# SSD opening: decay sums and exponential moved ahead of the transposes, token tiles turned in the order of the chunk states, skip products behind the copies

### What is the reference?

```python
z, xbc, dt_raw, q, zf, v, og = jnp.split(proj, [...], axis=-1)
xbc = jax.nn.silu(dwconv(xbc, conv_w, conv_b))
xs, bm, cm = jnp.split(xbc, [...], axis=-1)
dt = jax.nn.softplus(dt_raw + dt_bias)
a_dt = dt * (-jnp.exp(a_log))
xdt = xs32[:, :, None] * dt[..., None]
y_f, fin_f = ssd_chunked(xdt[:, :, 0], a_dt[:, :, 0], bm32, cm32, s0[:, 0])
y_b, fin_b = ssd_chunked(flip(xdt[:, :, 1]), flip(a_dt[:, :, 1]), flip(bm32), flip(cm32), s0[:, 1])
y = y_f + flip(y_b) + d_skip * xs32
y_ssd = rms_norm(y * jax.nn.silu(z), ssd_g)
```

### Which lines change?

The four sum products and the exponential come first on their engines. TensorE then transposes B and only the first two x tiles; the other three are transposed behind the first, second and third state product. The x tiles are taken in the order in which the states use them (tiles 4, 0, 3, 1, 2), and each state waits for its own tile alone. ScalarE casts the next weight tile behind the first x copy, and makes the skip products behind all x copies, ahead of the next z tile. VectorE makes the low part of that weight tile at the second state, no longer ahead of the opening.

```diff
@@ -202,6 +202,8 @@
 HG_PAIRS = [(PROMPT_TT, PROMPT_TT), (0, 3), (1, 2), (2, 1), (3, 0)]
 
 SSD_STATES = [(0, PROMPT_TT), (1, PROMPT_TT), (0, 0), (1, 3), (0, 1), (1, 2), (0, 2), (1, 1)]
+
+SSD_TURNS = list(dict.fromkeys(_t for _, _t in SSD_STATES))
 
 SSD_UNITS = [(t, q) for t in (PROMPT_TT, 0, 1, 2, 3) for q in range(2)]
 
@@ -714,10 +716,6 @@
                 pe.wait_ge(dt_ready, 1)
                 j = 7 * g
                 tok = lambda t: slice(t * P, (t + 1) * P)
-                transposes(j, [bcT[:, 0, tok(t)] for t in range(4)])
-                transposes(j + 1, [bcT[:, 0, tok(4)]])
-                for t in range(TT):
-                    transposes(j + 2 + t, [xsT[:, i, tok(t)] for i in range(4)])
                 for d in range(2):
                     a = adt[:, :, d * 16 + HPG * g:d * 16 + HPG * (g + 1)]
                     for n, m in enumerate(((GT, LT)[d], ONES)):
@@ -725,6 +723,10 @@
                         last = nc.tensor.matmul(ps[:, 2, o:o + TT * HPG].rearrange("p (t h) -> p t h", t=TT),
                                                 cm[:, m, :], a, start=True, stop=True)
                 last.then_inc(dsum_ready, 1)
+                transposes(j, [bcT[:, 0, tok(t)] for t in range(4)])
+                transposes(j + 1, [bcT[:, 0, tok(4)]])
+                for n in range(2):
+                    transposes(j + 2 + n, [xsT[:, i, tok(SSD_TURNS[n])] for i in range(4)])
                 pe.wait_ge(mod_ready, 2)
                 for n, (d, t) in enumerate(SSD_STATES):
                     n += g * len(SSD_STATES)
@@ -732,8 +734,11 @@
                     if n:
                         pe.wait_ge(st_ready, n)
                     if d == 0 and t == PROMPT_TT:
-                        pe.wait_ge(tr_done, 7 * (g + 1))
+                        pe.wait_ge(tr_done, j + 2)
                     nc.tensor.matmul(ps[:, 3, :], btok[:, t, :], xw, start=True, stop=True).then_inc(ls_ready, 1)
+                    turn_n = n % len(SSD_STATES) + 2
+                    if turn_n < TT:
+                        transposes(j + 2 + turn_n, [xsT[:, i, tok(SSD_TURNS[turn_n])] for i in range(4)])
                     a, b = ((n % len(SSD_STATES)) * 3, (n % len(SSD_STATES) + 1) * 3)
                     while a < b:
                         c = min(b, (a // KT + 1) * KT)
@@ -1218,6 +1223,15 @@
 
             def ssd(g, z1):
                 j = 7 * g
+                act.wait_ge(dsum_ready, g + 1)
+                nc.scalar.activation(dect[:].rearrange("p a t h -> p (a t h)"), ps[:, 2, 0:4 * TT * HPG],
+                                     ACT.Exp).then_inc(dexp_ready, 1)
+                tr_evac(j, btok[:, 0:4].rearrange("p t n -> p (t n)"), 4 * P)
+                tr_evac(j + 1, btok[:, 4], P)
+                for n, t in enumerate(SSD_TURNS):
+                    tr_evac(j + 2 + n, xtok[:, t], 4 * P)
+                    if n == 0:
+                        prep(z1)
                 if g:
                     act.wait_ge(yz_ready, 1)
                 for i in range(4):
@@ -1226,13 +1240,6 @@
                     last = nc.scalar.activation(ybuf[:, 4 * g + i], xsT[:, i], ACT.Copy,
                                                 scale=par("ssd_d", 4 * g + i))
                 last.then_inc(yd_ready, 1)
-                tr_evac(j, btok[:, 0:4].rearrange("p t n -> p (t n)"), 4 * P)
-                tr_evac(j + 1, btok[:, 4], P)
-                for t in range(TT):
-                    tr_evac(j + 2 + t, xtok[:, t], 4 * P)
-                act.wait_ge(dsum_ready, g + 1)
-                nc.scalar.activation(dect[:].rearrange("p a t h -> p (a t h)"), ps[:, 2, 0:4 * TT * HPG],
-                                     ACT.Exp).then_inc(dexp_ready, 1)
                 for i in range(1, 4):
                     evac(z1 + i - 1, zs[:, i], ACT.Silu)
                     if i < 3:
@@ -1438,7 +1445,6 @@
                 if g:
                     act.wait_ge(yz_ready, 1)
                 evac(t, zs[:, 0], ACT.Silu)
-                prep(t + 1)
                 ssd(g, t + 1)
                 t += 4
             for g in range(2):
@@ -1755,12 +1761,12 @@
                 for d in range(2):
                     last = V.tensor_tensor(wdec[:, d], dtt[:, :, hs(d)], dect[:, 2 * d], ALU.mult)
                 link(last)
-                dve.wait_ge(tr_done, 7 * (g + 1))
                 dve.wait_ge(s0_in, 16 * 2 * (g + 1))
                 for i, (d, t) in enumerate(SSD_STATES):
                     n = g * ns + i
-                    if i in (4, 7):
-                        prep(z1 + (1 if i == 4 else 2))
+                    if i in (1, 4, 7):
+                        prep(z1 + i // 3)
+                    dve.wait_ge(tr_done, 7 * g + 3 + SSD_TURNS.index(t))
                     if n:
                         dve.wait_ge(ls_ready, n)
                     V.tensor_tensor(xw.rearrange("p (h n) -> p h n", h=HPG),
```

### Where does the old version spend its time?

One profiled execution on the slowest core, in us unless ns is written; L12 is line 12 of the kernel. 1 busy time (PEld: TensorE's weight loads), 2 busy tenths in 40 slices (PEclk: granted clock), 3 DMA queues, 4 the chain that ended last, 5 costly groups with the idle time before them and its releaser, 6 DMA issues.

```text
span 2429.6 us, 35465 instructions
## 1 busy us (share of the span) xinstructions
PE 2288.0 (94%) x14713; PEld 2020.0 (83%) x14713; DVE 1460.3 (60%) x2194; ACT 839.6 (35%) x1601; POOL 177.0 (7%) x217
## 2 busy tenths in 40 slices
PE   5989889989999998999999999999998999999998
PEld 3868868889888887789999999798555799999997
DVE  4357482357334868667565556789676675555644
ACT  4355372211122135343222223533555442222222
POOL 0000000024101420120000000200000100000002
PEclk9989999999999999999999999999899999999999
DMA  7411205520352012222222212122000022222221
GB/s 293 171 36 52 84 1 204 183 95 1 112 200 79 10 70 78 87 71 87 68 89 74 75 61 87 50 79 70 5 1 1 27 88 61 87 79 63 95 70 44
DMA packets 43854, 193.60 MB, mean 80 GB/s; under 512 B 5008, under 2 KB 5008, under 8 KB 36912
## 3 DMA queue, kind: packets, MB, share of 16 engines
q1 hardware_dynamic: 41472, 178.10, 21.8%
q0 software_dynamic: 2224, 13.24, 1.5%
HBM read 183.72 MB, written 7.60 MB: 79 GB/s over the span
## 4 chain that ended last, share of the span: by engine, by line
PE 83%; DVE 10%; ACT 3%; issue 2%; DMA 1%; SPq 0%; POOL 0%; DVEq 0%; ACTq 0%
PE pg L873 30%; PE pg L912 16%; PE pg L663 16%; PE ps L818 5%; PE ps L1092 2%; PE pg L1072 2%; PE ps L637 2%; PE pg L1047 1%; PE ps L759 1%; PE ps L1047 1%; DMA ring<-in_wstream 1%; DVE rtb L1589 1%; PE ps L778 1%; DVE wlo L1563 1%; PE ps L781 1%
## 5 line engine op out<-in xcount | busy, mean ns | idle before, releaser
L873 PE MATMUL pg<-hh,xhi 128*128 128x320 f32 (+2 forms) x1008 | 314.9, 312 | 6.5 <-DVE hl L1677 6.5
L873 PE MATMUL pg<-hl,xhi 128*128 128x320 f32 (+2 forms) x1008 | 311.5, 309 | 0.0
L873 PE MATMUL pg<-hh,xlo 128*128 128x320 f32 (+2 forms) x1008 | 311.5, 309 | 0.0
L1563 DVE TENSOR_TENSOR wlo<-ring,whi 128x1024 fp32r<-128x1024 f32 x129 | 157.0, 1222 | 188.5 <-ACT whi L1135 188.3
L663 PE MATMUL pg<-hh,whi 128*128 128x320 f32 x976 | 239.8, 327 | 23.6 <-DVE hl L1595 10.4
L663 PE MATMUL pg<-hl,whi 128*128 128x320 f32 x976 | 225.9, 313 | 0.0
L663 PE MATMUL pg<-hh,wlo 128*128 128x320 f32 x976 | 225.8, 313 | 0.0
L663 PEld LDWEIGHTS pg<-hh,whi 128*128 128x128 f32 x976 | 166.1, 192 | 62.4 <-issue 51.6
L873 PE MATMUL pg<-hh,whi 128*128 128x320 f32 (+2 forms) x672 | 209.7, 312 | 3.3 <-DVE hl L1677 3.3
L873 PE MATMUL pg<-hl,whi 128*128 128x320 f32 (+2 forms) x672 | 207.6, 309 | 0.0
L873 PE MATMUL pg<-hh,wlo 128*128 128x320 f32 (+2 forms) x672 | 207.6, 309 | 0.0
(11 more groups left out here) (327 smaller groups left out, 4613.8 us busy)
## 6 DMA issues: line engine op xcount, KB each, us to landing
ring<-in_wstream SPq DMA_DIRECT2D x231, 512.0 KB, 3.7
adaring<-in_wada SPq DMA_DIRECT2D x21, 1024.0 KB, 4.9
ybuf<-in_wada SPq DMA_DIRECT2D x21, 1024.0 KB, 4.9
adabig<-in_wada SPq DMA_DIRECT2D x6, 1024.0 KB, 18.5
xk<-in_x SPq DMA_DIRECT2D x1, 2560.0 KB, 10.8
yssd_scratch<-ybuf POOLq DMA_DIRECT2D x2, 1280.0 KB, 5.8
xk<-yssd_scratch POOLq DMA_DIRECT2D x1, 2560.0 KB, 10.4
xk<-in_x_tok POOLq DMA_DIRECT2D x1, 2560.0 KB, 8.8
```

What stands on the lines that cost most here:

```text
L873: last = nc.tensor.matmul(out, w[:, k * P:(k + 1) * P], h[:, k, a:b], start=k == 0 and m == 0, stop=k == KT - 1 and m == 2)
L1563: V.tensor_tensor(lo, flat(ring[:, s % RING]), hi.bitcast(F32), ALU.subtract).then_inc(wlo_ready, 1)
```

### How fast was the old version?

| what | value |
|---|---|
| time, median of 3 (lowest, highest) | 2429.6 us (2429.53, 2431.59) |
| profiled execution: time; span | 2431.41 us; 2429.6 us |
| mean granted TensorE clock, share of full speed | 0.977 |
| busy: PE, DVE, ACT, POOL | 94%, 60%, 35%, 7% |
| chain that ended last, by engine: PE, DVE, ACT | 83%, 10%, 3% |
| group 2: first z tile taken out of PSUM by ScalarE | 269.83 to 270.53 us |
| group 2: starts of the first five state products | 282.98, 288.14, 291.63, 295.13, 298.87 us |
| group 1: starts of the first five state products | 132.89, 138.06, 141.55, 145.05, 148.79 us |
| five transposes of B in a row at the higher clock | 0.71 us |
| both copies of B out of PSUM | 0.73 us |
| x weighted by VectorE for one state; low part of one weight tile | 0.69 us; 1.22 us |

### What did the forecast say?

ScalarE's queue was taken to bind TensorE in each SSD opening; 8 us won there, less paybacks, leaves 3.5 us per group, 7 us for two, perhaps half a microsecond more from the clock: 2422.2 us, range 2417.5 to 2426.0.

### What happened to the run time?

About level: a run takes 0.35% less time than it did.

| | before | after |
|---|---|---|
| time, median (lowest to highest) | 2430.32 us (2429.04 to 2431.59, and one disturbed execution of 8897.16) | 2423.79 us (2413.98 to 2427.07) |
| ratio without the disturbed execution, with its 95% interval | | 0.9965 [0.9949, 0.998] |
| profiled execution: time; span; granted clock | 2431.41; 2429.6 us; 0.977 | 2416.85; 2415.0 us; 0.984 |

The kernel became faster: by 6.5 us between the medians, and by 8.5 us between the means without the disturbed execution (2430.3 and 2421.8 us), which agrees with the 0.35% of the ratio; its interval reaches from 0.2 to 0.5%.

What follows compares the result with a forecast made beforehand.

Steps and rivals of the forecast that it cites:

- The first state: Each SSD opening: after table load, exponential, copies, four transposes and VectorE's 0.69, first state product near 275, 8 us earlier.
- all of the old opening: Old SSD opening, 270.5 to 282.98 us: ScalarE's queue binds TensorE, nearly without a pause, all on the path.
- The payback at the fifth state: Late skip products (2.98) and table load (1.28) delay the z tile; fifth state at 295.4, TensorE alone ready near 292.7.
- The transposes between the states: Three groups of four transposes between states, about 0.6 us each where TensorE never rests: 1.8 us given back.
- The fifth state: Fifth state in the SSD stage: starts at 295.4 instead of 298.87, a gain of 3.5 us per group.
- from there the stage runs as before: Stage behind the fifth state: unchanged, so the 3.5 us gain per group stays.
- the clock at half a microsecond: Whole kernel: a shorter dip of the clock could add half a microsecond of gain.
- nothing later that could absorb the gain: Program behind the stage: nothing looks able to absorb the gain, as TensorE is 94% busy.
- the 7 that were forecast: Groups 1 and 2 together: same pattern, twice 3.5 gives 7 us gained.
- The rival that would have made the kernel slower: TensorE, fed in small pieces, stays at lower clock through eight states, about 1.6 us per block: 2434 us; slower 0.04.

### Why was the prediction right?

**The main cause.** The opening of each group was bound by ScalarE's queue, and the change took work out of it. The opening, from the first z tile's evacuation (ScalarE takes it out of PSUM) to the first state product, was 12.69 and 13.15 us long before (groups 1 and 2) and 5.06 and 5.12 after. The stage, which goes on until the third remaining z tile is evacuated, was 43.21 and 43.66 us long before and 39.13 and 39.14 after. The largest single piece are the four skip products of 2.98 us: with them alone moved behind the copies and the exponential, and nothing else changed, the kernel took 2422.55 us against 2430.37, about as much as the whole change (2423.79 against 2430.32). With them alone put back ahead of the copies in the changed kernel, it took 2427.34 us: the rest of the change without them brings 3.0 us. What each part of this rest is worth was not measured.

**The first state.** It was forecast 8 us earlier from the sum of table load, exponential, copies, four transposes and one weighting. It came 7.6 and 8.0 us earlier: 4.42 us behind the end of the z tile's evacuation, where the sum was 4.4. One reading was too simple. The prediction put all of the old opening down to ScalarE working nearly without a pause; in group 2 it waited five times for a transpose there, 2.3 us together, and TensorE made these transposes at the lower clock.

**The payback at the fifth state.** The prediction said that the last x copy, the skip products and the table load of the Silu function would hold up the next z tile and with it the weight cast and the fifth state, by 2.7 us. TensorE waited 2.57 us there in group 2. The cause is shown: with the skip products behind that z tile the wait fell to 0.91 us, the stage became 3.3 and 3.2 us shorter, and the kernel took 2416.93 us. The table load lay open too, 1.28 us at 284.87, where ScalarE before had 11.34 us of idle time to put it in. The Trainium skill, page "ScalarE: Activation LUTs", section "What ACT_TABLE_LOAD costs", gives 1283 ns for the load and 1380 ns more for a drain; the trace agrees with the first figure (1.28 us). It shows no drain on either side of the load, which starts 0.02 us behind the end of the z tile's evacuation (267.52); the exponential starts 1.30 us after the load's start (267.54 to 268.84). Here the measurement decides.

**The transposes between the states.** They were put at 1.8 us for three groups. Measured: states 3.94 us apart instead of 3.50, so 1.3 us. But their true cost is larger, as they also hold back ScalarE's last x copy, to 15.1 us into the stage, as the prediction had it. With all five x tiles transposed ahead of the states the first state came at 6.6 us instead of 5.1, and yet the stage took 35.6 and 35.7 us instead of 39.1; the kernel took 2416.24 us.

**The steps that were off and cancelled.** The fifth state was forecast 3.5 us earlier, and "from there the stage runs as before". In fact the fifth state came 5.7 and 6.1 us earlier, and most of the difference is the clock, which did not fall at the opening any more (granted clock 1.00 in the opening and in the first four states, before 0.74 and 0.89). Before, the first state was 5.16 us ahead of the second, where at the full clock it is 3.50: 1.66 us. And the stage did not run as before from the fifth state on: the clock fell behind the 2.57 us wait, and fifth to sixth state took 5.14 us instead of 3.60 in group 2. So the dip was moved from the first to the fifth state. The sum of both, 4.1 and 4.5 us per group, is near the 3.5 forecast because two effects of the clock of about the same size stood against each other. That they did is luck: the prediction had put the clock at half a microsecond for the whole, and this is its mis-sized term.

**What came behind the stage.** The prediction saw nothing later that could absorb the gain. In group 2 something did: behind the stage, in the group's output units, the same work took 15.00 us before and 16.55 after, with one fall of the clock that was not there before. The windows, before and then after (stretch, its length, busy time of PE, PEld, DVE, ACT and POOL, granted TensorE clock, DMA share, GB/s):

```profile
330.00:345.00 15.00, 13.49 (x105) 9.71 (x106) 14.55 (x28) 12.78 (x36) 0.00 (x0) 1.00 0.01 2
```

```profile
322.47:339.02 16.55, 14.94 (x104) 10.90 (x106) 14.72 (x28) 12.68 (x36) 0.00 (x0) 0.90 0.00 1
```

It took 16.55 us at 0.90 in all four profiled kernels with the exponential moved ahead, and 15.00 at 1.00 in the two without; why is open. So of the 4.5 us of group 2 there remain 2.97, and 4.13 of group 1 as nothing was lost behind it. Both groups together are 7.1 us shorter: the 7 that were forecast, and near the 6.5 of the medians.

**What is not the change's direct work.** Between the two profiled spans lie 14.6 us, and the two groups make up 7.1 of them. Another 1.1 us were lost ahead of group 1 (its first z tile is evacuated at 121.33, before at 120.21). The rest, 8.6 us, was gained far behind the change: 1.5 us in the 25 us before the time 1575 (25.07 us there before and 23.57 after, at a granted clock of 0.86 and 0.93), and 7.1 from there on. Windows over the same piece of program, from one VectorE instruction in the second layer to the end, show the latter. Before:

```profile
1575.00:1829.20 254.20, 239.24 (x1642) 183.27 (x1643) 199.88 (x317) 117.91 (x231) 1.08 (x2) 0.95 0.12 37
1829.20:2429.60 600.40, 579.08 (x3550) 524.16 (x3550) 355.69 (x494) 191.44 (x384) 26.80 (x20) 0.99 0.19 62
```

After:

```profile
1567.50:1817.80 250.30, 232.97 (x1642) 179.96 (x1642) 199.71 (x318) 117.88 (x231) 1.08 (x2) 0.98 0.12 38
1817.80:2415.00 597.20, 574.97 (x3550) 520.09 (x3550) 355.51 (x494) 191.50 (x384) 26.81 (x20) 1.00 0.20 62
```

The same instructions take 7.1 us less at a higher granted clock, more than 1200 us behind the change. In the profiles of the four kernels made by undoing, moving or adding parts of the change this piece took 854.6 us as before. Of the ten executions of the changed kernel three had a granted clock of 0.984 or 0.985 and took 2414.0 to 2416.9 us; the others had 0.978 to 0.980 and took 2420.6 to 2427.1. Of twenty executions of the kernel before none had more than 0.980. Whether the change makes this better case more frequent, by shifting the later stages in time, stays open.

The rival that would have made the kernel slower, a clock that stays down through all eight states, did not come: the granted clock of the first four was 1.00. Its price was also too low: 1.6 us for each of the seven further states is some 11 us per group and 22 for both if nothing absorbs it, where 2434 us holds about 12.

### What carries over to other kernels?

Work that can be put off, in an in-order engine's queue, should go to where the engine really is idle, not merely behind the first thing that waits: against the changed kernel the same four products cost 2.9 us of the two stages when put back in front of the copies, and moving them one more step back, behind the next z tile, took 6.5 us off the two stages. Look at what the engine must do next in the same queue, and count a table load that was hidden so far. Starting the first of a chain earliest is not the aim when it delays the helper's last piece: transposing everything first started the chain of states 1.5 us later and ended the stage 3.4 to 3.5 us earlier.

### What did the runs show of the hardware?

TensorE's lower level (1.2 GHz, half of 2.4) followed each longer wait of the stage. In the kernel before, it followed over 4 us of waiting for the B copies (granted clock 0.74 in the opening of group 2; 0.83 with the skip products put back), and again the 2.35 us of idle time ahead of the first state product (0.89 up to the fifth). With the skip products moved alone it followed the 2.59 us ahead of the first state product (0.84 up to the fifth), and in the changed kernel the 2.57 us ahead of the fifth (0.89 behind it). With the skip products moved further back, and with all x tiles transposed ahead, TensorE had only shorter waits in the stage (the longest 1.8 us of idle time before a weight load). The granted clock stayed at 1.00 throughout, and the stage took under 36 us. The price is to be read in the distance of two states: 5.14 us instead of 3.60. A wait of 2.6 us cost about 4.1 us here, and its removal gave 3.2 to 3.3 although 0.9 us of it stayed. This is a finding about the stage alone: the fall behind the stage of group 2, at 325 us of the changed kernel, came although no wait in the 10 us ahead of it was longer than 0.94 us.

The Trainium skill, page "TensorE: Matmul & The Clock Gate", section "HAM oscillation — how this bites in real kernels", describes a tensor engine that waits some 3 to 5 us for data, falls back to half rate and starts the next piece cold, at every piece. The trace agrees in kind, with a wait for another engine in place of the data, and here waits of 2.35 to 2.59 us were followed by a fall as well.
